# Two-layer diffusion trunk on one core: the key score matmuls of an expert unit placed one per slot, and four diagonal buffers

## The chip, the core and the metric

One core of one Trainium2 chip runs the whole kernel. The number that counts is the device time of one execution in microseconds (us), the median of several runs. The engines are TensorE (PE, with its weight loads listed as PEld), VectorE (DVE), ScalarE (ACT), GpSimd (POOL, which here issues the gathers) and SyncE (SP, which issues the other loads); 16 DMA engines move the data.

## What is computed

Two layers, each a mixer (a chunkwise mLSTM and a neighbourhood attention) followed by an expert stage. The change touches the expert stage alone. Cut to that:

```python
def _peer(u, wq, sub_keys, up, down):
    def block(ub):                                   # 128 tokens
        q = (ub @ wq).reshape(tb, PEER_HEADS, 2, PEER_DKEY // 2)
        s1 = jnp.einsum('thd,hnd->thn', q[:, :, 0], sub_keys[:, 0])
        s2 = jnp.einsum('thd,hnd->thn', q[:, :, 1], sub_keys[:, 1])
        t1, i1 = lax.top_k(s1, PEER_TOPK)            # 16 of 128
        t2, i2 = lax.top_k(s2, PEER_TOPK)
        ...
        top, pos = lax.top_k(cand, PEER_TOPK)        # 16 of 256 sums
        g = jax.nn.softmax(top.astype(jnp.float32), axis=-1)...
        act = jax.nn.gelu(jnp.einsum('td,tkd->tk', ub, up[eidx]))
        return jnp.einsum('tk,tkd->td', g * act, down[eidx])
```

For each token and each of 8 heads, 16 experts are picked; of each, one row of `up` and one of `down` (1024 floats each) are fetched. Layer 0 does this for 768 tokens (6 tiles of 128), layer 1 for 512 (4 tiles).

## The kernel before

**Tiles, units and slots.** The expert stage runs over tiles of 128 tokens, one token per partition. A *unit* is one head of one tile; a tile has 8 units (h = 0 to 7), so there are 48 units in layer 0 and 32 in layer 1. A unit has 16 *slots* (k = 0 to 15), one per picked expert. The engines work on these slots as a pipeline, joined by counting semaphores:

- POOL (`gather`, L1174) issues one indirect DMA per slot: 128 rows of 8 KB, the `up` row and the `down` row of the expert side by side, into one of 8 ring buffers (`RING = 8`, L45). The gather for a ring buffer waits on `L.slot_done`, which PE raises when it has weighed the slot that held the buffer 8 slots earlier. For each half unit it also waits on `L.idx_ready`.
- DVE (`unit`, from L1564) waits for the rows, forms the dot product with the token's vector (L1571), and ACT applies gelu to it (L1081). After the dot of slot k+1, DVE builds for slot k a 128x128 diagonal matrix of gate times activation (`make_diag`, L1562).
- PE (`weigh`, L834 to L836) multiplies that diagonal with the `down` half of the ring buffer, two matmuls of 512 columns, accumulating over all 128 slots of a tile in two PSUM banks (`ps[0]`, `ps[1]`). The trace shows each fp32 matmul as two, so a weighing has four entries of L836.

**The diagonal buffers.** `diag` has two buffers, k % 2. `make_diag` for slot k therefore waits until `L.slot_done` says that slot k-2 has been weighed.

**Routing, ahead of time.** `LEAD = 2`: during unit n, DVE picks the experts of unit n+2 (`route`, L1493 to L1541, three steps per slot, finished by k = 11). It reads key scores from PSUM bank 2, which PE fills: in its unit n, before the weighing of slot `KEY_AT = 8`, PE issues all eight key score matmuls (256 columns, one per 128 of the contraction; `key_scores`, L802 to L809, L808 in the trace, 16 entries) of the unit three ahead. They wait on `L.route_read`, that is until DVE has read the bank's previous content, and raise `L.key_mm`, for which `route` waits at the start of unit n+1. ACT's `keep_uT`, before it overwrites the transposed tokens, waits for the last `L.key_mm` of the tile.

**Tile changes.** At the end of a tile PE closes the accumulation (`close`, L889), ACT copies it out (L1108), and PE opens the next one (L861). DVE does the residual and layer norm of the tile just ended in the first two units of the next tile (`settle`, steps at k = 2, 4, 6, 8, 10 of unit 0 and at k = 1, 3, 5, 7 of unit 1; L1604 to L1623) and prepares the tile after it in unit 2 (`modulate`). In the first tile of a layer PE also computes folded key weights (`fold`), with its key scores at slot 11; those units (`folding_unit`) keep their key scores in one place.

The order on each engine is the order of the code; nothing is rearranged by a scheduler. The lines of `weigh` and of the two waits:

```python
e.wait_ge(sem("L.diag_ready"), n + (k + 1))                       # L834, PE
...diag[:, k % 2, :], ring[k % RING][:, D + hf * 512:D + (hf + 1) * 512]...
e.wait_ge(sem("L.slot_done"), un * UN + (k - 1))                  # L1561, DVE
e.wait_ge(sem("L.slot_done"), un * TOPK + (k + 1 - RING))         # L1192, POOL
```

## Time and profile before

| | |
|---|---|
| median of 3 runs | 4533.48 us (4533.02 to 4533.63) |
| profiled execution, its own time | 4533.35 us |
| its span, first to last instruction | 4531.2 us |
| expert stage, layer 0 / layer 1 | about 697 to 2665 us / 3239 to 4510 us of the span |
| busy: PE, DVE, POOL, ACT | 84%, 71%, 34%, 18% of the span |
| mean DMA rate over the span | 328 GB/s |

The stretches of the expert stage are told apart by their lines: L836 is PE's weighing, L808 the key scores, L1571 the dot product, L1562 the diagonal, L1174 the gather. A shift of the whole between span and time is 2.15 us, at start and end. A row's bracket says how long its engine stood idle before it and what released it.

### The profile page before, as it was taken

What the parts mean: (1) busy time and instruction counts of PE and PEld (TensorE: products, weight loads), DVE (VectorE), ACT (ScalarE), POOL (GpSimd) and SP (SyncE); (2) the same over time, 40 slices, a digit from 0 to 9 for tenths busy, and PEclk for the clock granted to TensorE, in tenths of its full rate; (3) what the DMA queues carried; (4) which work ended last, traced back from release to release, by engine and by line L of the source; (5) the groups of instructions that cost most, each with busy time, mean ns of one, the idle gap of its engine ahead of it and who ended that gap; (6) DMA issues with size and microseconds to landing.
All of it is one profiled execution on the core that took longest, in us unless ns stands there. A gap on an engine that the chain in (4) does not pass through costs nothing.

```text
span 4531.2 us, 46775 instructions
## 1 busy us (share of the span) xinstructions
PE 3799.6 (84%) x11600; PEld 1792.0 (40%) x11600; DVE 3214.8 (71%) x8355; ACT 805.8 (18%) x2178; POOL 1550.5 (34%) x1425
## 2 busy tenths in 40 slices
PE   7998798887888888888888869988988888788886
PEld 3435554433333333333333335455543333333332
DVE  3106757788888878888888752085888888888885
ACT  2002421111111111111111121033221111111111
POOL 1100104444444444444444410011344444444442
PEclk8998999999999999999999999989999999999999
DMA  7632128999999999999999961123799999999998
GB/s 276 218 113 63 66 112 362 421 415 396 421 418 401 422 416 394 421 402 395 422 405 413 419 241 56 54 79 122 325 421 408 402 419 421 384 417 422 398 421 336
DMA packets 243589, 1486.11 MB, mean 328 GB/s; under 512 B 24960, under 2 KB 49792, under 8 KB 72688
## 3 DMA queue, kind: packets, MB, share of 16 engines
q0 software_dynamic: 191232, 1385.58, 74.7%
q1 hardware_dynamic: 52208, 98.79, 6.3%
q8 instruction: 62, 1.02, 0.1%
q14 instruction: 87, 0.71, 0.0%
HBM read 1477.87 MB, written 2.21 MB: 327 GB/s over the span
## 4 chain that ended last, share of the span: by engine, by line
PE 37%; DVE 21%; DMA 20%; issue 16%; POOL 3%; DVEq 1%; ACT 1%; SPq 0%; POOLq 0%; ACTq 0%; PEldq 0%
DMA arena<-in_updown,arena 18%; PE psum L836 13%; PE psum L808 6%; PE psum L643 4%; PE psum L658 3%; PE psum L778 3%; DVE arena L1562 3%; DVE arena L1571 2%; POOL arena L1174 2%; PE psum L663 2%; DVE arena L1531 1%; DVE arena L1536 1%; DVE arena L1534 1%; PE psum L692 1%; PE psum L733 1%
## 5 line engine op out<-in xcount | busy, mean ns | idle before, releaser
L836 PE MATMUL psum<-arena 128*128 128x512 f32 x5120 | 2429.6, 613 | 529.9 <-DVE arena L1562 529.3
L1174 POOL DMA_INDIRECT arena<-in_updown,arena x1280 | 1460.9, 1141 | 2050.9 <-PE psum L836 1635.0
L1571 DVE CUSTOM_DVE_ANT_0 arena<-arena 128x1024 bf16<-128x1024 f32 x1280 | 1566.5, 1224 | 364.6 <-DMA arena<-in_updown,arena 322.3
L836 PEld LDWEIGHTS psum<-arena 128*128 128x128 f32 x5120 | 919.6, 191 | 1958.9 <-DVE arena L1562 1137.9
L1081 ACT ACTIVATE arena<-arena 128x1 f32<-128x1 f32 x1280 | 258.9, 203 | 2694.0 <-DVE arena L1571 2688.5
L1562 DVE TENSOR_SCALAR arena<-CN,arena 128x128 f32<-128x128 f32 x1280 | 445.3, 348 | 185.4 <-PE psum L836 156.8
L808 PE MATMUL psum<-arena 128*128 (+1 forms) x1280 | 292.2, 382 | 5.6 <-DVE arena L1468 5.6
L808 PEld LDWEIGHTS psum<-arena 128*128 128x128 f32 x1280 | 244.7, 192 | 72.3 <-issue 42.6
L1168 POOL TENSOR_TENSOR arena<-arena 128x256 f32<-128x256 f32 x64 | 49.7, 806 | 613.5 <-DMA arena<-in_bias 613.5
L643 PE MATMUL psum<-arena 128*128 128x512 f32 (+1 forms) x672 | 238.3, 511 | 2.4 <-DMA arena<-in_w_in 2.4
L643 PEld LDWEIGHTS psum<-arena 128*128 128x128 f32 x672 | 127.4, 193 | 117.9 <-issue 106.9
L658 PE MATMUL psum<-arena 128*128 128x512 f32 x352 | 154.2, 595 | 0.0
L778 PE MATMUL psum<-arena 128*128 128x512 f32 x320 | 140.8, 598 | 1.1 <-DVEq L441 1.1
L1081 ACT ACT_TABLE_LOAD x86 | 110.3, 1283 | 1.5
L1571 DVE DVE_READ_ACCUMULATOR2_ANT arena<- 128x1 f32 x1280 | 105.4, 82 | 0.0
L733 PE MATMUL psum<-CN,arena 128*128 128x128 f32 x288 | 51.4, 308 | 62.7 <-DVE arena L1429 62.5
L658 PEld LDWEIGHTS psum<-arena 128*128 128x128 f32 x352 | 66.0, 190 | 87.7 <-issue 85.2
L1069 ACT ACT_TABLE_LOAD x78 | 100.1, 1283 | 2.2
L692 PE MATMUL psum<-arena 128*128 128x129 f32 x624 | 91.8, 309 | 8.7 <-DVE arena L1360 5.4
L692 PEld LDWEIGHTS psum<-arena 128*128 128x128 f32 x624 | 84.4, 218 | 34.9 <-issue 15.5
L778 PEld LDWEIGHTS psum<-arena 128*128 128x128 f32 x320 | 61.0, 192 | 74.6 <-issue 74.4
L678 PE MATMUL psum<-arena 64*128 64x512 f32 x96 | 66.1, 796 | 27.9 <-DVE arena L1360 26.3
(195 smaller groups left out, 2569.5 us busy)
## 6 DMA issues: line engine op xcount, KB each, us to landing
arena<-in_ada_w POOLq DMA_DIRECT2D x40, 1024.0 KB, 5.5
arena<-in_updown,arena POOLq DMA_INDIRECT x1280
arena<-in_wq SPq DMA_DIRECT2D x16, 1024.0 KB, 18.3
arena<-in_w_in SPq DMA_DIRECT2D x6, 2048.0 KB, 10.1
arena<-in_w_in SPq DMA_DIRECT2D x24, 512.0 KB, 4.1
arena<-in_ada_w SPq DMA_DIRECT2D x4, 2048.0 KB, 14.3
arena<-in_bias SPq DMA_DIRECT2D x16, 512.0 KB, 3.9
arena<-in_w_out SPq DMA_DIRECT2D x2, 4096.0 KB, 12.8
```

The costliest lines, as they stand in the source:

```text
L643: mm = e.matmul(bank[:, 0:width], wch[:, c % 3, k, :], uT[:, k, cols], start=(k == 0), stop=(k == KD - 1))
L658: mm = e.matmul(bank[:], uT[:, k, i * P:(i + 1) * P], wtok[:, s, k, :], start=(k == 0), stop=(k == KD - 1))
L692: mm = e.matmul(bank[:, d * (DV + 1):(d + 1) * (DV + 1)], WD2[h % 2][:, d, at(i, j):at(i, j) + P], vml[:, i, h, :], start=(i == src[0]), s ...
L733: mm = e.transpose(bank[:, a * P:(a + 1) * P], prob[:, n % JOB_SLOTS, a * P:(a + 1) * P], ident)
L778: mm = e.matmul(ps[2 * (m % 2) + hf][:], mixT[:, k, (t0 + m) * P:(t0 + m + 1) * P], wo[:, k, hf * 512:(hf + 1) * 512], start=(k == 0), sto ...
L808: mm = e.matmul(bank[:, 0:2 * NKEY], uTs[:, k, :], wk_heads[:, bass.ds(h, 1), :, k, :].rearrange("p a f n -> p (a f) n"), start=(k == 0), ...
L836: mm = e.matmul(ps[hf][:], diag[:, k % 2, :], ring[k % RING][:, D + hf * 512:D + (hf + 1) * 512], start=False, stop=False, skip_group_chec ...
L1069: e.activation(gate_all[:, bass.ds(slot * TOPK, TOPK)], gate_all[:, bass.ds(slot * TOPK, TOPK)], ACT.Exp).then_inc(sem("L.gexp"), 1)
L1081: e.activation(acts[:, k:k + 1], dots[:, k:k + 1], ACT.Gelu_apprx_tanh).then_inc(sem("L.act_done"), 1)
L1174: e.indirect_dma_start(ring[k % RING], None, updown, bass.IndirectOffsetOnAxis(ap=idx16[:, k:k + 1], axis=0)).then_inc(sem(f"rows{k % RING ...
L1562: e.tensor_scalar(diag[:, k % 2, :], ident, acts[:, k:k + 1], gate_all[:, bass.ds(slot * UN + k, 1)], ALU.mult, ALU.mult).then_inc(sem("L. ...
L1571: e.tensor_tensor_reduce(prod[:, k % 2, :], ring[k % RING][:, 0:D], u, 1.0, 0.0, ALU.mult, ALU.add, dots[:, k:k + 1]).then_inc(sem("L.dot_ ...
```

## The change

The eight key score matmuls of a unit no longer stand together before the weighing of slot 8. One stands before the weighing of each of slots 5 to 12. The wait for `L.route_read` stands before the first. `diag` has four buffers, and `make_diag` for slot k waits for the weighing of slot k-4. The folding units of a layer's first tile keep their key scores together at slot 11; they share the four diagonal buffers.

```diff
-KEY_AT = 8
+KEY_AT = 5
+DIAGS = 4
...
-        diag = r(2, P)
+        diag = r(DIAGS, P)
...
+                def key_score(h, bank, k):
+
+                    mm = e.matmul(bank[:, 0:2 * NKEY], uTs[:, k, :], wk_heads[:, bass.ds(h, 1), :, k, :].rearrange("p a f n -> p (a f) n"),
+                                  start=(k == 0), stop=(k == KD - 1), skip_group_check=True)
+                    if k == KD - 1:
+                        mm.then_inc(sem("L.key_mm"), 1)
...
-                        mm = e.matmul(ps[hf][:], diag[:, k % 2, :], ring[k % RING][:, D + hf * 512:D + (hf + 1) * 512],
+                        mm = e.matmul(ps[hf][:], diag[:, k % DIAGS, :], ring[k % RING][:, D + hf * 512:D + (hf + 1) * 512],
...
-                        if k == KEY_AT and key_head is not None:
-                            key_scores(un + LEAD + 1, key_head, ps[2], un + LEAD + 2)
+                        if key_head is not None and KEY_AT <= k < KEY_AT + KD:
+                            if k == KEY_AT:
+                                e.wait_ge(sem("L.route_read"), un + LEAD + 2)
+                                e.sem_inc(sem("pe_token"), 1)
+                            key_score(key_head, ps[2], k - KEY_AT)
...
-                        if not (isinstance(un, int) and un * UN + k <= 1):
-                            e.wait_ge(sem("L.slot_done"), un * UN + (k - 1))
-                        e.tensor_scalar(diag[:, k % 2, :], ident, acts[:, k:k + 1], gate_all[:, bass.ds(slot * UN + k, 1)], ALU.mult, ALU.mult).then_inc(sem("L.diag_ready"), 1)
+                        if not (isinstance(un, int) and un * UN + k < DIAGS):
+                            e.wait_ge(sem("L.slot_done"), un * UN + (k + 1 - DIAGS))
+                        e.tensor_scalar(diag[:, k % DIAGS, :], ident, acts[:, k:k + 1], gate_all[:, bass.ds(slot * UN + k, 1)], ALU.mult, ALU.mult).then_inc(sem("L.diag_ready"), 1)
```

On PE, in the loop over the units of a later tile, before the change, from the weighing of slot 7 (L836) over the key scores (L808) to that of slot 8:

```order
L836 MATMUL psum<-arena 128x512 [waits L.diag_ready]
L836 MATMUL psum<-arena 128x512
L806 REGISTER_ALU
L808 ISA [waits L.route_read]
L808 MATMUL psum<-arena 128x256
...
L834 REGISTER_ALU
L836 MATMUL psum<-arena 128x512 [waits L.diag_ready]
```

The same loop after the change, from the end of the weighing of slot 4 (L840 is now the weighing, L806 the key score):

```order
L840 MATMUL psum<-arena 128x512
L850 REGISTER_ALU
L806 ISA [waits L.route_read]
L806 MATMUL psum<-arena 128x256
L838 REGISTER_ALU
L840 MATMUL psum<-arena 128x512 [waits L.diag_ready]
L840 MATMUL psum<-arena 128x512
L806 ISA
L806 MATMUL psum<-arena 128x256
```

Each key score matmul now stands ahead of a wait for a diagonal, and the wait for the bank three slots earlier than it did.

On DVE, in a looped unit, the dot product of slot 2 and the diagonal of slot 1 before the change:

```order
L1571 ISA arena<-arena 128x1024 [waits L.route_read,rows2]
L1571 ISA arena 128x1
L1559 REGISTER_ALU
L1562 ISA [waits L.slot_done,L.act_done]
L1562 TENSOR_SCALAR arena<-CN,arena 128x128
```

and after it:

```order
L1579 ISA arena<-arena 128x1024 [waits L.route_read,rows2]
L1579 ISA arena 128x1
L1567 REGISTER_ALU
L1569 REGISTER_ALU [waits L.act_done]
L1570 ISA [waits L.slot_done]
L1570 TENSOR_SCALAR arena<-CN,arena 128x128
```

Two diagonals of each looped unit, those of slots 1 and 2, need one more register instruction for the value of the wait. Nothing else on DVE moves, and nothing on ACT, POOL and SP.

## Rows read from the trace of the kernel before

**Rows 1.** The page: the gathers' queue (packets, MB, share), and the chain by line.

```profile
q0 software_dynamic: 191232, 1385.58, 74.7%
...
DMA arena<-in_updown,arena 18%; PE psum L836 13%; PE psum L808 6%; PE psum L643 4%; PE psum L658 3%; PE psum L778 3%; DVE arena L1562 3%; DVE arena L1571 2%; POOL arena L1174 2%; PE psum L663 2%; DVE arena L1531 1%; DVE arena L1536 1%; DVE arena L1534 1%; PE psum L692 1%; PE psum L733 1%
```

**Rows 2.** Busy time by window: both expert stages, and one stretch of ordinary units.

```profile
core 0: us, PE busy (x) PEld busy (x) DVE busy (x) ACT busy (x) POOL busy (x), PEclk, DMA share, GB/s
697.00:2665.00 1968.00, 1641.28 (x4033) 720.38 (x4032) 1610.69 (x4258) 317.88 (x962) 876.79 (x765) 0.99 1.00 411
3239.00:4510.00 1271.00, 1063.26 (x2624) 466.76 (x2623) 1031.69 (x2723) 203.86 (x621) 557.41 (x494) 0.99 1.00 412
1504.00:1625.00 121.00, 100.56 (x243) 43.51 (x242) 99.15 (x268) 19.32 (x60) 54.95 (x48) 1.00 1.01 421
```

**Rows 3.** PE in order of time, ordinary units: start, us, line, count, idle before.

```profile
1502.48 1.98 PE L836 MATMUL psum<-arena 128*128 128x512 f32 x4 [0.90 <-DVE arena L1562]
1504.30 3.62 PE L808 MATMUL psum<-arena 128*128 x16
1507.75 10.59 PE L836 MATMUL psum<-arena 128*128 128x512 f32 x24
...
1542.51 1.98 PE L836 MATMUL psum<-arena 128*128 128x512 f32 x4 [0.90 <-DVE arena L1562]
```

**Rows 4.** The same on PE in unit 0 of the third tile.

```profile
1372.87 5.40 PE L836 MATMUL psum<-arena 128*128 128x512 f32 x8 [2.06 <-DVE arena L1562]
...
1381.67 1.98 PE L836 MATMUL psum<-arena 128*128 128x512 f32 x4 [0.77 <-DVE arena L1562]
1383.49 3.62 PE L808 MATMUL psum<-arena 128*128 x16
1386.94 13.90 PE L836 MATMUL psum<-arena 128*128 128x512 f32 x32
```

**Rows 5.** DVE there.

```profile
1383.76 0.34 DVE L1562 TENSOR_SCALAR arena<-CN,arena 128x128 f32<-128x128 f32 x1
...
1388.93 0.35 DVE L1562 TENSOR_SCALAR arena<-CN,arena 128x128 f32<-128x128 f32 x1 [2.22 <-PE psum L836]
```

**Rows 6.** POOL there.

```profile
1384.46 1.58 POOL L1174 DMA_INDIRECT arena<-in_updown,arena  x1 [1.81 <-PE psum L836]
1389.65 1.58 POOL L1174 DMA_INDIRECT arena<-in_updown,arena  x1 [3.60 <-PE psum L836]
```

**Rows 7.** Busy time by window there.

```profile
1388.00:1390.00 2.00, 2.00 (x6) 0.81 (x5) 1.06 (x2) 1.75 (x3) 0.35 (x1) 1.00 0.94 356
1390.00:1392.00 2.00, 2.00 (x6) 0.90 (x5) 1.77 (x4) 0.20 (x1) 1.70 (x2) 1.00 0.52 156
```

**Rows 8.** Windows of 17 us from the key scores: first, last of 8 units 0; 8 units 1.

```profile
1057.00:1074.00 17.00, 17.00 (x49) 8.93 (x47) 13.02 (x34) 7.26 (x14) 9.66 (x8) 1.00 0.85 311
...
4216.00:4233.00 17.00, 17.00 (x49) 8.93 (x47) 12.38 (x33) 7.27 (x14) 9.88 (x8) 1.00 0.87 315
...
1099.00:1116.00 17.00, 17.00 (x49) 8.93 (x47) 12.22 (x30) 4.20 (x10) 9.17 (x8) 1.00 0.95 361
...
4258.00:4275.00 17.00, 17.00 (x49) 9.12 (x48) 11.90 (x32) 4.40 (x11) 8.26 (x8) 1.00 0.99 388
```

**Rows 9.** The same window in a unit without layer norm work.

```profile
1338.00:1355.00 17.00, 16.54 (x47) 8.63 (x46) 11.86 (x28) 4.20 (x10) 9.61 (x7) 1.00 0.99 399
```

**Rows 10.** The two looped tile starts, windows up to the key scores.

```profile
2010.00:2041.00 31.00, 22.92 (x42) 7.97 (x41) 25.87 (x69) 2.91 (x11) 9.93 (x9) 0.89 0.93 357
3858.00:3889.00 31.00, 21.23 (x42) 7.57 (x41) 26.60 (x69) 2.91 (x11) 9.17 (x9) 0.94 0.94 358
```

**Rows 11.** DVE in the first of these.

```profile
2013.50 0.69 DVE L1630 COPY arena<-arena 128x1024 f32<-128x1024 f32 x1 [5.69 <-issue]
```

**Rows 12.** Granted clock in unit 0 of the third tile, windows.

```profile
1372.00:1374.00 2.00, 1.13 (x2) 0.63 (x3) 1.90 (x8) 0.20 (x1) 1.36 (x1) 0.82 1.01 420
1374.00:1376.00 2.00, 2.00 (x3) 0.62 (x2) 1.97 (x5) 0.20 (x1) 0.00 (x0) 0.50 1.03 430
```

More of the change, by code:

```diff
@@ L801, in turn_u, with key_scores @@
                     mm.then_inc(sem("L.uT_mm"), 1)
-                def key_scores(unit, h, bank, reads):
-                    if reads is not None:
-                        e.wait_ge(sem("L.route_read"), reads)
+                def key_score(h, bank, k):
[3 more added lines that the diff above has]
+                        mm.then_inc(sem("L.key_mm"), 1)
+                def key_scores(h, bank):
                     for k in range(KD):
-                        mm = e.matmul(bank[:, 0:2 * NKEY], uTs[:, k, :], wk_heads[:, bass.ds(h, 1), :, k, :].rearrange("p a f n -> p (a f) n"),
-                                      start=(k == 0), stop=(k == KD - 1))
-                    mm.then_inc(sem("L.key_mm"), 1)
+                        key_score(h, bank, k)
                 def first_scores(h):
```

5 lines of the change are left out of this document (3 added, 2 removed).

## The prediction

> **What bounds the kernel now.** I began with the page. Its chain of waits by line gives PE's key score line, L808, 6% of the span, more than any line of DVE [rows 1]. Read alone, that promises 0.06 x 4531 = about 270 us for getting the key scores out of the way. The next view forbids it. The windows over the expert stage [rows 2] show a DMA share of 1.00 in both layers. In ordinary units the DMA engines move 421 GB/s at a share of 1.01 while PE is busy 100.6 of 121 us, DVE 99.2 and POOL 55: the DMA engines are the one resource with nothing left. A unit there takes 1542.51 - 1502.48 = 40.0 us, or 2.50 us per slot [rows 3], and no order of PE's work can beat that. The bytes that the gathers move (1385.6 MB in their queue [rows 1]) are the same after the change.
>
> So the question is only where the DMA engines fall below 421 GB/s. Over the stages they run at 411 and 412 [rows 2]. The loss is 1968 x (1 - 411/421) = 46.7 us in layer 0 and 1271 x (1 - 412/421) = 27.2 us in layer 1: **73.9 us in all, the ceiling of any gain here.** A window's rounding of half a GB/s makes that 74 plus or minus 4.
>
> Where is it lost? Look at the windows of 17 us that begin with the eight key scores [rows 8]. In the eight units 0 that follow a tile change they read 311, 334, 318, 319, 320, 311, 321 and 315 GB/s (first and last shown), mean 318.6: 17 x (1 - 318.6/421) = 4.13 us each, 33.1 us together. In the eight units 1 they read 361, 367, 361, 351, 371, 401, 390 and 388, mean 373.8: 1.91 us each, 15.3 together. The two looped tile starts lose 31 x (1 - 357/421) and 31 x (1 - 358/421) = 9.3 us before their key scores [rows 10]; there DVE stands for 5.69 us on nothing that the profile names, before the first instruction of the tile [rows 11], and the change does not touch that. What is left, 73.9 - 33.1 - 15.3 - 9.3 = 16.2 us, is spread over the other units in pieces such as 17 x (1 - 399/421) = 0.9 us, again right behind the key scores [rows 9].
>
> **How the key scores come to cost DMA time.** Follow unit 0 of the third tile. Layer norm work makes DVE slow in its first ten slots, so PE is late. It weighs slot 7 at 1381.67, spends 1383.49 to 1386.94, 3.45 us, on the key scores, then weighs the eight other slots without a gap at 13.90/8 = 1.74 us each [rows 4]. The diagonal of slot 8 was built at 1383.76 and ready 0.34 later [rows 5]: its weighing could have begun at 1384.1 and began at 1386.94. POOL's gathers wait for weighings. One is issued at 1384.46, the next only at 1389.65 [rows 6], 5.2 us apart where the DMA engines eat one in 2.50. They run dry: 356, then 156 GB/s [rows 7]. In ordinary units the same block costs nothing, because PE is not already late there.
>
> **The change part by part.**
>
> *The key scores, spread.* The same 16 entries, 3.45/8 = 0.43 us per slot in slots 5 to 12. In an ordinary slot PE weighs for 1.74 of 2.50 us, so 0.76 is idle and the 0.43 fits in; PE is never late and DVE is what it waits for. Cover: PE's idle time at the wait for a diagonal. In unit 0 of a tile the scores of slots 5 to 7 fall into idle stretches (0.77 us before slot 7 [rows 4]) and cost nothing. The score of slot 8 ends at 1383.49 + 0.43 = 1383.9, so slot 8 is weighed from 1384.1, 2.8 us earlier. From there a slot takes 1.74 + 0.43 = 2.17 us up to slot 12: slot 9 is 2.4 earlier, slot 10 2.0, slot 11 1.5, slots 12 to 15 1.1. The gather that waited until 1389.65, 5.2 us behind its predecessor, comes at about 1386.9, 2.4 us behind it, and those after it 2.17 apart, under the 2.50 that the DMA engines need. So the queue, thin as it is, no longer runs dry. It stays thin, since DVE's lag from the layer norm is still there. What a thin queue costs is bounded by rows: nothing in most ordinary units (421 [rows 2]), 0.9 in some [rows 9], and by a straight line in PE's lateness 1.9. (The block makes PE 3.45 - 0.76 = 2.7 us late in ordinary units, where almost nothing is lost. In this unit 0 the key scores begin 45 us after those of the unit before, at 1383.49 [rows 4] and about 1338 [rows 9], where 40.0 would be on time: 5.0 late, and 7.7 behind the block, with 4.1 lost. After the change 7.7 - 2.8 = 4.9 stay.) I take 1.5 in units 0, with ends 0.3 and 2.3, and 0.5 in units 1, with ends 0 and 1.2. Gain: 8 x (4.13 - 1.5) = 21.0 and 8 x (1.91 - 0.5) = 11.3 us. Of the 16.2 us in other units I take two thirds, 10.8; ends 5 and 15.
>
> *Four diagonal buffers.* They end DVE's waits for PE, 2.22 us at 1388.93 in the example [rows 5]. On the path to the gathers stands the weighing, not the diagonal, and PE has no gap in that stretch [rows 4], so by themselves they release no gather earlier: 0 in units 0. Their worth is that DVE enters the next unit with less lag; ends 0 and 1 us per tile change, and it is included in the 0.5 for units 1.
>
> *What is given back.* Before, each stall of the DMA engines gave DVE and PE time to catch up. Now lag of unit 0 is carried into unit 1, at most the 1.1 to 1.5 us that slots 12 to 15 are still late. I charge 0.5 us for each of eight tile changes, 4 us; ends 0 and 9.
>
> *The waits that move.* The wait for `L.route_read` stands at slot 5 instead of 8; DVE raises it after the dot of slot 1, and PE cannot weigh slot 5 before DVE has done the dot of slot 6, so it is met: 0. `L.key_mm` comes four slots later, at slot 12. `route` needs it only after the first dot of the next unit, and with four buffers the diagonal of slot 15 already needs slot 11 weighed; what can remain is one key score, 0.43 us, with PE fed meanwhile: 0. ACT's `keep_uT` waits for the tile's last one behind the gelu of slot 15; three to four weighings, 5 to 7 us, cover its copies. DVE's two more register instructions per looped unit matter only in the 16 units where DVE is full; their price is not in the rows and lies under the shortest DVE entries, some 0.1 us each: 0 to 3 us, taken 1. In the first tile of each layer the folding units keep their block, and nothing is gained.
>
> *Sum:* 21.0 + 11.3 + 10.8 - 4 - 1 = **38 us**. Against the execution's own 4533.35 us (0.13 from the median 4533.48) that is **4495 us**.
>
> **The rivals.**
>
> *The stall goes, and more with it.* If the queue's reserve decides as a threshold, all of 33.1 + 15.3 + 16.2 = 64.6 us goes: 4469 us. For it: slot 8 is weighed 2.8 us earlier, and the gathers never come slower than 2.50. Against it: ordinary units with a lateness of only 2.7 us lose 0.9 us at times [rows 9], so a thin queue does cost something. Chance 8%.
>
> *DVE is the cause.* The layer norm puts DVE 5 us behind, and this lag, not PE's block, may empty the ring; the block is then only where it becomes visible. The key scores' move gives only what is lost in other units, 5 to 10 us, and a few from units 1: 4533 - 12 = 4521 us; between 4512 and 4530. For it: the loss is 4.1 us behind a tile change and next to nothing elsewhere with the same block. Against it: nine us before the block the rate there is still 420 to 430 [rows 12], with DVE already late, and the gap between two gathers is the block. Chance 13%.
>
> *No effect that can be measured*, because the slower catching up (2.17 for 1.74 us) and the carried lag give all back: within 9 us of 4533. Chance 5%.
>
> *Slower: the clock.* The granted clock in the expert stages is 0.99 to 1.00 [rows 2], and falls to its lower level, 1.2 GHz, for short stretches after a gap of PE such as the 2.06 us before 1372.87, where two weighings took 5.40 us instead of 3.6 [rows 4, 12]. The change takes away PE's dense stretch of 10.59 us in every unit [rows 3] and leaves a gap in each slot. If it is that stretch that keeps the clock up, PE goes to 1.2 GHz often. A unit needs 16 x 1.74 + 3.45 = 31.3 us of PE at full clock; it becomes the bound when more than (40.0 - 31.3)/31.3 = 28% of that runs at half clock. At 35% a unit takes 42.2 us, 2.2 more, over some 74 units 165 us: 4700 us. Against it: slots 0 to 7 of ordinary units are without dense work already, for 20 us, at a clock of 1.00. Chance 4%. The Trainium skill speaks for this rival (TensorE: Matmul & The Clock Gate, A second HAM failure mode: psum-queue depth-cycling): a kernel that went round its PSUM banks left PE idle briefly between groups of matmuls, and its clock swung between the two levels. By that rule the time is the 4700 us above; the ordinary units of this trace, with such gaps and a granted clock of 1.00, do not bear it out.
>
> **How the numbers follow.** The forecast, 4495 us, has 70%. Its own ends: the gains at their lowest are 8 x 1.8 + 8 x 0.7 + 5 = 25, less 9 and 3, 13 us, which all at once is unlikely; half of that shortfall gives 4508. At their highest, 8 x 3.8 + 8 x 1.9 + 15 = 60.6, 4473. The range takes the forecast whole, from 4473, and reaches into the DVE rival up to 4520; left out are the threshold case, half of the DVE rival, no effect and slower. A measurement of this kernel tells 0.2%, 9 us, from no change. Faster by more than that: the forecast (70), the threshold (8), and most of the DVE rival (8), 86%. Within: the rest of that rival and no effect, 10%. Slower: 4%.
>
> **What would show it.** On PE, L808 in eight pairs between weighings, with no stretch of 16. In the windows behind slot 8: at least 380 GB/s in units 0 of a tile (318.6 before) and 405 in units 1 (373.8), over both stages 416 to 417. Ordinary units at 421 and 40.0 us as before. POOL: no 5.2 us between gathers. DVE: waits for PE nearly gone. The two stands of 5.7 us are still there. It is wrong if units 0 stay near 320 GB/s with the gathers evenly spaced (then DVE's lag is the cause), or if the granted clock in ordinary units falls below 0.97.

## The result and the profile after

The changed kernel takes **4523.77 us** (median of 9 runs, 4519.87 to 4528.76) beside 4533.63 us for the kernel before (9 runs on the same chip). The ratio is 0.9975, 95% interval [0.9965, 0.9985]: 9.9 us faster, where 38 were forecast (4495, range 4473 to 4520). The profiled execution took 4522.77 us with a span of 4520.8. Of the runs below one is left out of its kernel's figure, a run of e3 in a slower state (4571.44 us at a granted clock of 0.88).

The page of the changed kernel, chain by line and the groups that the change touches (L840 weighs, L806 is a key score, L1570 builds a diagonal, L1579 takes the dot product):

```profile
DMA arena<-in_updown,arena 28%; PE psum L840 12%; PE psum L644 4%; PE psum L659 3%; PE psum L779 3%; DVE arena L1570 3%; PE psum L806 2%; DVE arena L1579 2%; PE psum L664 2%; DVE arena L1539 1%; DVE arena L1544 1%; PE psum L693 1%; DVE arena L1542 1%; PE psum L734 1%; PE psum L592 1%
...
L1579 DVE CUSTOM_DVE_ANT_0 arena<-arena 128x1024 bf16<-128x1024 f32 x1280 | 1568.2, 1225 | 519.9 <-DMA arena<-in_updown,arena 487.2
...
L1570 DVE TENSOR_SCALAR arena<-CN,arena 128x128 f32<-128x128 f32 x1280 | 444.9, 348 | 18.3 <-ACT arena L1089 16.1
```

The key scores fell from 6% of the chain to 2%, and DMA rose from 18% to 28% [rows 1]. DVE no longer waits for PE ahead of a diagonal: 18.3 us of idle time, now for ACT, where the same group of the kernel before lost 185.4 us, 156.8 of them to PE:

```profile
L1562 DVE TENSOR_SCALAR arena<-CN,arena 128x128 f32<-128x128 f32 x1280 | 445.3, 348 | 185.4 <-PE psum L836 156.8
```

The waits that the change set out to remove are gone, and what DVE waits for now is data.

PE in unit 0 of the third tile in order of time, from the weighing of slot 8:

```profile
1382.71 1.98 PE L840 MATMUL psum<-arena 128*128 128x512 f32 x4
1384.53 0.59 PE L806 MATMUL psum<-arena 128*128 x2
1384.96 1.88 PE L840 MATMUL psum<-arena 128*128 128x512 f32 x4
...
1387.11 1.88 PE L840 MATMUL psum<-arena 128*128 128x512 f32 x4
```

From slot 8 on a slot takes 1387.11 - 1384.96 = 2.15 us, against 2.17 in the forecast [rows 4]. POOL there:

```profile
1380.42 0.94 POOL L1182 DMA_INDIRECT arena<-in_updown,arena  x1 [2.30 <-PE psum L840]
1383.02 1.58 POOL L1182 DMA_INDIRECT arena<-in_updown,arena  x1 [1.66 <-PE psum L840]
1385.52 1.96 POOL L1182 DMA_INDIRECT arena<-in_updown,arena  x1 [0.92 <-PE psum L840]
1387.78 1.45 POOL L1182 DMA_INDIRECT arena<-in_updown,arena  x1 [0.30 <-issue]
1389.80 0.94 POOL L1182 DMA_INDIRECT arena<-in_updown,arena  x1 [0.57 <-issue]
```

The gap of 5.2 us between gathers [rows 6] has gone; they come 2.0 to 2.6 us apart. The windows of 17 us from the key score of slot 8 read so, the first of the eight units 0, then the first of the eight units 1, and last both expert stages:

```profile
1057.00:1074.00 17.00, 16.76 (x44) 7.90 (x42) 14.37 (x38) 7.36 (x15) 10.59 (x8) 1.00 0.96 373
...
1098.00:1115.00 17.00, 16.32 (x44) 7.92 (x43) 13.40 (x35) 4.41 (x12) 9.43 (x8) 1.00 1.01 420
...
697.00:2665.00 1968.00, 1655.07 (x4039) 712.47 (x4037) 1611.66 (x4264) 319.68 (x966) 831.29 (x765) 0.99 1.00 411
3239.00:4510.00 1271.00, 1072.12 (x2614) 460.87 (x2612) 1024.71 (x2704) 204.02 (x620) 525.06 (x490) 0.99 0.99 409
```

In these windows nearly all of the forecast came: the units 0 read 373, 353, 360, 365, 383, 386, 390, 386, mean 374.5 (318.6 before [rows 8]), and the units 1 read 420, 405, 422, 422, 408, 423, 421, 424, mean 418.1 (373.8 before). That is 8 x (4.13 - 17 x (1 - 374.5/421)) = 8 x (4.13 - 1.88) = 18.0 us and 8 x (1.91 - 0.12) = 14.3 us, 32 together. But the stages did not follow; the second even reads 409 (the fixed windows hold a little of what comes behind the shorter stage, which is why the tables below follow the tile changes instead). So some two thirds of a local gain was given back elsewhere. Windows that follow each of the eight tile changes (from PE's last operation for the old tile, L889 before, L897 after) find the place. Loss against 421 GB/s, us, summed over the eight:

```
us from the tile change   -20..0   0..25   25..45   45..110   110..290    sum
before                      2.3     7.8     36.2      13.3       2.6      62.3
after                       0.9    30.2     18.9       0.6       0.4      51.0
```

What the change was for, it did: 36.2 to 18.9 and 13.3 to 0.6. But **22.4 us came back in the first 25 us behind the tile change**, a stretch that the change touches only at its end. One of the eight tile changes, the looped one of layer 1, has 7.1 us of it (3.0 us lost before, 10.1 after): there DVE stands for 10.59 us where it stood for 5.65 in the kernel before. The other seven have 15.3 us. The third tile change in both kernels, before first:

```profile
1355.00:1380.00 25.00, 19.29 (x39) 7.30 (x39) 21.95 (x61) 2.48 (x10) 8.47 (x8) 0.93 1.01 423
```

and after:

```profile
1355.00:1380.00 25.00, 18.50 (x43) 7.29 (x41) 21.81 (x58) 2.54 (x11) 8.26 (x8) 1.00 0.99 397
```

DVE, PE and POOL do nearly the same work in both, and both kernels pause their gathers there for the same 6.68 us, since PE must wait for the old tile's sums to be copied out (the rows are of the changed kernel; before, the pause is from 1357.52 to 1364.20):

```profile
1356.00 0.94 POOL L1182 DMA_INDIRECT arena<-in_updown,arena  x1 [0.78 <-PE psum L840]
1362.68 1.34 POOL L1182 DMA_INDIRECT arena<-in_updown,arena  x1 [5.74 <-PE psum L840]
```

The same pause cost nothing before (423 GB/s) and costs 25 x (1 - 397/421) = 1.4 us now. So something must differ ahead of the pause, and what the trace shows to differ is the DMA engines' reserve. The trace holds the moment at which each of the sixteen DMA engines reports its part of a gather. Before the change the first and the last of the sixteen reports lie 2.5 us apart on average, after it 4.1; in the eight gathers ahead of a tile change 2.9 and 5.2. That is where the experiments go.

### The profile page after: what moved, and what is told of

It reads as the page before. It is cut to its first block, busy times and chain, and to the rows that moved or that the text cites. A ratio compares the mean times of both kernels' runs of the same rounds, so it can differ in the third digit from the quotient of the medians.

```text
span 4520.8 us, 46835 instructions
## 1 busy us (share of the span) xinstructions
PE 3821.9 (85%) x11600; PEld 1780.2 (39%) x11600; DVE 3207.4 (71%) x8355; ACT 804.8 (18%) x2178; POOL 1477.1 (33%) x1425
## 4 chain that ended last, share of the span: by engine, by line
PE 33%; DMA 30%; DVE 20%; issue 14%; POOL 1%; DVEq 1%; ACT 1%; SPq 0%; POOLq 0%; ACTq 0%; PEldq 0%
DMA arena<-in_updown,arena 28%; PE psum L840 12%; PE psum L644 4%; PE psum L659 3%; PE psum L779 3%; DVE arena L1570 3%; PE psum L806 2%; DVE arena L1579 2%; PE psum L664 2%; DVE arena L1539 1%; DVE arena L1544 1%; PE psum L693 1%; DVE arena L1542 1%; PE psum L734 1%; PE psum L592 1%
## 5 line engine op out<-in xcount | busy, mean ns | idle before, releaser
L840 PE MATMUL psum<-arena 128*128 128x512 f32 x5120 | 2480.0, 612 | 496.9 <-DVE arena L1570 492.6
L1182 POOL DMA_INDIRECT arena<-in_updown,arena x1280 | 1386.8, 1083 | 2112.2 <-PE psum L840 1769.7
L1579 DVE CUSTOM_DVE_ANT_0 arena<-arena 128x1024 bf16<-128x1024 f32 x1280 | 1568.2, 1225 | 519.9 <-DMA arena<-in_updown,arena 487.2
L840 PEld LDWEIGHTS psum<-arena 128*128 128x128 f32 x5120 | 904.2, 190 | 1765.6 <-DVE arena L1570 1066.7
L1570 DVE TENSOR_SCALAR arena<-CN,arena 128x128 f32<-128x128 f32 x1280 | 444.9, 348 | 18.3 <-ACT arena L1089 16.1
L806 PE MATMUL psum<-arena 128*128 (+1 forms) x1280 | 367.3, 383 | 5.6 <-DVE arena L1476 5.6
L806 PEld LDWEIGHTS psum<-arena 128*128 128x128 f32 x1280 | 246.5, 193 | 266.6 <-issue 259.9
L659 PE MATMUL psum<-arena 128*128 128x512 f32 x352 | 154.2, 595 | 0.0
L779 PE MATMUL psum<-arena 128*128 128x512 f32 x320 | 139.1, 593 | 1.1 <-DVEq L442 1.1
L1579 DVE DVE_READ_ACCUMULATOR2_ANT arena<- 128x1 f32 x1280 | 105.5, 82 | 0.0
## 6 DMA issues: line engine op xcount, KB each, us to landing
arena<-in_wq SPq DMA_DIRECT2D x16, 1024.0 KB, 18.3
arena<-in_w_in SPq DMA_DIRECT2D x6, 2048.0 KB, 10.3
```

The costliest lines, as they stand in the source:

```text
L659: mm = e.matmul(bank[:], uT[:, k, i * P:(i + 1) * P], wtok[:, s, k, :], start=(k == 0), stop=(k == KD - 1))
L779: mm = e.matmul(ps[2 * (m % 2) + hf][:], mixT[:, k, (t0 + m) * P:(t0 + m + 1) * P], wo[:, k, hf * 512:(hf + 1) * 512], start=(k == 0), sto ...
L806: mm = e.matmul(bank[:, 0:2 * NKEY], uTs[:, k, :], wk_heads[:, bass.ds(h, 1), :, k, :].rearrange("p a f n -> p (a f) n"), start=(k == 0), ...
L840: mm = e.matmul(ps[hf][:], diag[:, k % DIAGS, :], ring[k % RING][:, D + hf * 512:D + (hf + 1) * 512], start=False, stop=False, skip_group_ ...
L1182: e.indirect_dma_start(ring[k % RING], None, updown, bass.IndirectOffsetOnAxis(ap=idx16[:, k:k + 1], axis=0)).then_inc(sem(f"rows{k % RING ...
L1570: e.tensor_scalar(diag[:, k % DIAGS, :], ident, acts[:, k:k + 1], gate_all[:, bass.ds(slot * UN + k, 1)], ALU.mult, ALU.mult).then_inc(sem ...
```

## The experiments

Two theories were on the table for the first four. **LAG** is nearest to the forecast: the gathers come late behind a tile change because PE and DVE are late. **SKEW**: the sixteen DMA engines drift apart while they are all busy, the slowest sets the long-run rate, and the time lost behind a tile change is mostly that drift paid back.

### One half of the change at a time

e1 takes the spread alone (after with two buffers):

```diff
-DIAGS = 4
+DIAGS = 2
```

> The changed kernel with two diagonal buffers again; only the key scores are spread. Two theories of where the expected 38 us stayed. LAG: what the ring loses behind a tile change is set by how late VectorE is there (layer norm and the copy-out of the accumulators), and TensorE's block of key scores only adds to it. SKEW: the 16 DMA engines drift out of step (one gather's landings spread over 2.5 us before, over 4 to 7 us in the changed kernel), the fast ones run dry first, and what shows as loss behind a tile change is that drift being paid back, whatever the order of PE. Both say that the spread carries the whole gain and the buffers none: ratio to before 0.9975, between 0.9965 and 0.9990, some 4524 us. If the buffers matter, this one is near 1.000.

Measured: 4520.0 us, ratio 0.9969 [0.9957, 0.9981]. e2 takes the four buffers alone, with the block of key scores left at slot 8:

```diff
-        diag = r(2, P)
+        diag = r(DIAGS, P)
...
-                            e.wait_ge(sem("L.slot_done"), un * UN + (k - 1))
+                            e.wait_ge(sem("L.slot_done"), un * UN + (k + 1 - DIAGS))
```

> Four diagonal buffers, but the eight key scores together before slot 8 as before. LAG and SKEW: the gathers wait for weighings, which the block delays as before, so 4531 to 4534 us, ratio 0.999 to 1.000. If the buffers carry the gain, 4524.

Measured: 4533.29 us, ratio 0.9997 [0.9989, 1.0006]. The spread carries the gain, and the buffers none that can be measured, much as the forecast had it.

### Without the layer norm's work

e3 (after) and e4 (before) cut the expert stage's layer norm to 1 to 16 columns, so their results are not the reference's. One of the changed lines:

```diff
-                        lc.link(e.tensor_tensor(xt, ysb, ln2r[:, 1, :], ALU.add))
+                        lc.link(e.tensor_tensor(xt[:, 0:16], ysb[:, 0:16], ln2r[:, 1, 0:16], ALU.add))
```

> The changed kernel with the layer norm behind each expert tile cut to 1 to 16 columns of 1024 (left out in effect; the same instructions and waits, each short). The result is not the reference's. VectorE is then no longer late in units 0 and 1; the copy-out wait of 2.2 us and the two stands of 5.7 us stay. LAG: the 4 to 5 us lost behind each of eight tile changes go, 25 to 32 us: 4492 to 4499 us (ratio about 0.991), and ordinary units stay at 421 GB/s. SKEW: the drift has to be paid somewhere; less than 15 us go, 4509 us or more (ratio over 0.9945), and stretches in the middle of a tile fall below 419 GB/s. The work at the very end of each layer is shorter too, 2 x 5 us in both cases, which comes off both figures.

> The kernel before with the same layer norm cut. The result is not the reference's. LAG: units 0 and 1 become ordinary units, which lose 0 to 1.4 us behind their key scores; 33 + 15 us fall to some 10: 4495 us, less 10 for the ends of the layers. SKEW: about the time of the kernel before less 15 to 25 us, ends included, and within 0.2% of the changed kernel with the same cut.

Measured: 4500.60 us, 0.9927 [0.9915, 0.994], and 4504.26 us, 0.9935 [0.9922, 0.9948]. Two things follow. Without DVE's extra work the order of the key scores is worth nothing that can be measured (3.7 us, the runs and the intervals overlap): the block costs only where the norm has made DVE late. And neither theory has both: e3 fell between LAG's 4492 to 4499 and SKEW's 4509, close to LAG's end, and e4 far above LAG's 4485 and some 5 us below SKEW's 4509 to 4519, though within 0.2% of e3, as SKEW had it.

### The layer norm moved, not removed

e5 (after) and e6 (before) move the layer norm's steps to the slots in which `route` has finished:

```diff
-SETTLE_FIRST = (2, 4, 6, 8, 10)
-SETTLE_REST = (1, 3, 5, 7)
-MODULATE_AT = (2, 4)
-SQRT_AT = 13
+SETTLE_FIRST = (11, 12, 13, 14, 15)
+SETTLE_REST = (12, 13, 14, 15)
+MODULATE_AT = (12, 13)
+SQRT_AT = 15
```

> The changed kernel with the layer norm steps of the expert stage moved within the units: the settling steps of a tile's unit 0 from slots 2 to 10 to slots 11 to 15, those of the other units from slots 1 to 7 to slots 12 to 15, modulate from 2 and 4 to 12 and 13, the square root to slot 15. Nothing is left out. LAG (the DMA engines fall back behind a tile change because DVE is late there): the layer norm no longer stands on top of route's work, DVE is late by less, and the gain is at most what e3 without the norm showed within the tiles, about 21 us less the 10 us of shorter layer ends, so 11 us: 4509 to 4517. SKEW (the sixteen DMA engines drift apart over a tile and the time behind a tile change is that drift paid back): lateness only chooses the place at which the drift is paid: 4518 to 4526. A third: the steps queue up at the tile's end and make DVE later than before: slower, 4527 to 4540.

> The kernel before with the same move of the layer norm steps as e5. It tells whether the block of key scores costs anything once DVE's extra work lies elsewhere. LAG: the block at slot 8 meets a DVE on time and costs nothing, so the time equals e5's within 3 us, 4509 to 4520. SKEW: it equals e5's too, but at 4518 to 4526. My forecast's own mechanism (the block empties the queue by itself, and the norm only adds): it stays 10 us or more above e5, 4528 to 4536.

Measured: 4516.71 us, 0.9961 [0.9947, 0.9974], and 4517.92 us, 0.9965 [0.9952, 0.9979]. Equal again. Moving DVE's steps in the kernel before gives 16 us by the ratio (4535.37 us was the kernel before in this comparison) without touching PE's order. So the block does not empty the queue by itself, as the expectation of e6 put it (4528 to 4536). The forecast's text was more careful than that sentence: it had the block cost nothing where PE is not already late, and e4 and e6 bear this out. e5 and e6 lie in LAG's ranges and outside SKEW's, e5 by 1.3 us and e6 by 0.1, which is less than their runs differ among themselves, so they do not decide between the two.

### ACT's copy moved

e7 puts ACT's copy out of the old tile's sums behind the second gelu of the next tile's unit 0, in place of ahead of the first:

```diff
...
+                        if k == TAKE_AT and settled is not None:
+                            take(settled)
...
```

> The changed kernel with ACT's copy out of the tile's accumulators, which stands ahead of the first gelu of the next tile and makes DVE wait 2.17 us for it, moved behind the second gelu. LAG: eight tile changes lose up to 2.17 us less each, at most 17 us, and I expect half, 4512 to 4518. SKEW: within 3 us of the changed kernel, 4518 to 4526. A third: PE cannot begin the next tile's accumulation before the banks are copied out, so PE becomes later by as much as DVE gets earlier: no gain or a loss, 4522 to 4535.

Measured: 4515.75 us, 0.9961 [0.9948, 0.9975], in LAG's range. e8 has both e5's and e7's edits; its expectation is from after e9 and names a new theory:

> The changed kernel with both the layer norm steps at slots 11 to 15 (e5) and ACT's copy of the accumulators behind the second gelu (e7). Nothing is left out. A new theory, FETCH, stands beside LAG now: in the run with the short dot product fifteen of the sixteen DMA engines land a gather within 1 to 2 us of each other and one lands 5 to 9 us behind, and its distance grows by 1.0 us each time that a packet of instructions (queue 14 of the page, 8 KB) is fetched, about seven times per 128 gathers. The slowest DMA engine, the one that also fetches instructions, sets the rate: 318.3 us for 128 gathers and 1.0 us for each such fetch. FETCH puts the floor of this kernel at e9's 4506, so the two gains of 7 and 8 us do not add up: 4508 to 4514. LAG adds them: 4506 to 4511.

Measured: 4516.98 us, 0.9961 [0.9947, 0.9974]. Gains of 7 and 8 us over the changed kernel make 7 together. They do not add up, against LAG's 4506 to 4511, but e8 is also above FETCH's 4514, by 3 us.

### DVE never late: the run that broke the ceiling

e9 is the changed kernel with a dot product that costs DVE 0.2 us in place of 1.2:

```diff
-                            e.tensor_tensor_reduce(prod[:, k % 2, :], ring[k % RING][:, 0:D], u, 1.0, 0.0, ALU.mult, ALU.add, dots[:, k:k + 1]).then_inc(sem("L.dot_done"), 1)
+                            e.tensor_tensor_reduce(prod[:, k % 2, 0:64], ring[k % RING][:, 0:64], u[:, 0:64], 1.0, 0.0, ALU.mult, ALU.add, dots[:, k:k + 1]).then_inc(sem("L.dot_done"), 1)
```

> The changed kernel with the dot product of every slot taken over 64 of its 1024 columns (the rest of the dot product is left out). DVE then has over a microsecond to spare in each slot and is never late in the expert stage, the gathers and all their bytes are unchanged, and PE needs 2.17 us of 2.50. LAG: with DVE on time the DMA engines run at 421 GB/s throughout, so all of the 50 us that the changed kernel still loses go, and some 10 us at the layer ends as well: 4460 to 4475. SKEW: 128 gathers still take 322 to 324 us, not the 318.8 that 421 GB/s would give, since the slowest DMA engine sets the long-run rate: 4490 to 4505. The rate in short stretches stays 421 to 424 and falls somewhere in each tile although no engine but the DMA engines has work waiting.

Measured: 4506.22 us, 0.9937 [0.9924, 0.9951]. LAG's 4460 to 4475 is out by 31 us; SKEW's 4490 to 4505 by 1.2. Ordinary units of e9, where the kernel before read 421 [rows 2], and who DVE waited for in that window:

```profile
1504.00:1625.00 121.00, 105.07 (x243) 42.28 (x243) 54.68 (x267) 19.17 (x59) 45.93 (x49) 1.00 1.01 414
```

```profile
DVE arena L1579 <- DMA arena<-in_updown,arena: 60.3, 48, 2.0
```

DVE is busy 54.7 of 121 us and waits for data before each of its 48 dot products. In this stretch no engine is late, and the DMA engines, at a busy share of 1.01, deliver **less** than with a late DVE. So 421 GB/s is not what they can hold.

The reports of e9's sixteen DMA engines show why. For each gather, worked out from the trace's landing events: the first report, and how far behind it the 14th, 15th and 16th come (us); between them the packets that queues 8 and 14 moved.

```
gather  first report   14th  15th  16th
 276     1398.63        1.7   1.7   6.6
 277     1401.12        1.6   1.7   7.6
         1406.66  queue 14, 8192 bytes, 0.33 us
 290     1433.42        1.6   1.7   7.6
         1435.23  queue 8, 16384 bytes, 1.02 us
 291     1435.90        1.6   3.2   7.6
 292     1438.39        1.6   3.2   7.6
 293     1440.87        1.6   3.2   8.6
         1447.69  queue 14, 8192 bytes, 0.33 us
 309     1481.55        1.1   2.3   7.7
 310     1484.04        1.1   2.3   8.6
         1490.27  queue 14, 8192 bytes, 0.33 us
```

Fourteen or fifteen engines keep together, 2.49 us per gather, and **one is far behind**. Its distance stays the same to 0.1 us for ten and more gathers, and then steps up by 1.0. Each step belongs to a packet of queue 14: gather 277's last report is at 1401.12 + 7.6 = 1408.7, the first one behind the packet of 1406.66; gather 293's at 1440.87 + 8.6 = 1449.5, the first one behind the packet of 1447.69; gather 310's at 1492.6, the first behind 1490.27. Over all of e9's expert stages the last report of a gather comes 2.485 us behind that of the gather before (median), and 3.44 where a packet of queue 14 starts between the two (62 cases, mean 3.23). So it is no steady drift of unlike engines. One of the sixteen, it follows, also fetches instructions, and a fetch mostly puts it 1.0 us behind, though the packet itself takes 0.33. Averaged over a stage, the third-last report of a gather comes 1.2 to 1.4 us behind the first in every kernel here; only the last one differs, 2.5 us in the kernel before and 6.2 in e9. With eight slots in the ring the fifteen cannot run ahead of the one for ever: from then on they wait for it, and the rate is its rate. I call this **FETCH**.

### The price of a fetch

Every run's page has the line for queue 14. e10 and e10b add instructions to e9's DVE program that cost it only spare time (e10b has 4 in place of 8):

```diff
...
+                            for x in range(8):
+                                e.memset(pad[:, 8 * k + x:8 * k + x + 1], 0.0)
...
```

> e9 (the changed kernel with the dot product over 64 of 1024 columns, the rest left out) with eight memsets of one column to an unused place behind every slot's dot product: 128 DVE instructions more per unit, so about twice as many, and some 0.5 us of DVE's spare time per slot. No byte of data, no wait and no gather changes. FETCH: the packets in queue 14 rise from 88 by 50 to 110 (if they carry DVE's program), each costs the last DMA engine 1.0 us, 4556 to 4616. If DMA engines drift for another reason, or queue 14 is not DVE's program: as e9, 4504 to 4510, since DVE has the time to spare.

> As e10 with four memsets per slot in place of eight, for a second dose: 64 DVE instructions more per unit. FETCH: 25 to 55 packets more in queue 14, and half of e10's loss, 4531 to 4561; above all the time stays on the line of 1.0 us per additional packet. Otherwise 4504 to 4510.

Measured: e10 4587.79 us, 1.0117 [1.0101, 1.0132]; e10b 4534.96 us, 1.0 [0.999, 1.0009]. Queue 14 on the page of each (packets, MB, share of sixteen engines), e9 first:

```profile
q14 instruction: 88, 0.72, 0.0%
```

e10b:

```profile
q14 instruction: 115, 0.93, 0.1%
```

e10:

```profile
q14 instruction: 163, 1.34, 0.1%
```

27 more packets cost 28.7 us, 75 more cost 81.6: **1.06 and 1.09 us per packet**. The packets are not in proportion to the instructions (64 and 128 more per unit), presumably since longer loops are fetched again on their way round, and the time follows the packets. That queue 14 carries DVE's program is shown by the same runs: nothing but DVE's program grew. DVE was not the bound in e10's ordinary units, the same as above: there it is busy 59.7 us of 121 and waits 54.2 for data.

```profile
1504.00:1625.00 121.00, 104.19 (x240) 41.76 (x240) 59.66 (x640) 18.96 (x58) 45.34 (x48) 1.00 1.00 410
```

Over the whole of e10 there is a rival: DVE's stands on nothing that the profile names add up to 74 us, against 20 in e9. In e10b they are 21, as in e9, and its price per packet is the same. In e10 too the last reports come 3.45 us apart where a packet lies between them and 2.48 elsewhere (medians), so the rival can have at most a small part.

The Trainium skill says of this (Runtime: NRT & Kernel Launch, Instruction fetch mechanics) that the sequencer fetches its program ahead through a DMA queue of its own, so that crossing a block's boundary is mostly hidden. For DVE that holds in these ordinary units, where it waits for data and not for its program; for a DMA engine with no time to spare it does not, and the measured 1.06 to 1.09 us decide.

### Fewer fetches

e11 is e8 with DVE's unit 2 taken into the loop over units. e14 and e15 are the changed kernel and the kernel before with two loops of DVE made one, and nothing else:

```diff
-                        with e.Fori(3, PH - LEAD) as h:
+                        with e.Fori(3, PH if more else PH - LEAD) as h:
                             unit(t, h, h - 1, h - LEAD, True, iter(()), ())
-                        with e.Fori(PH - LEAD, PH) as h:
-                            unit(t, h, h - 1, h - LEAD, more, iter(()), ())
+                        if not more:
+                            with e.Fori(PH - LEAD, PH) as h:
+                                unit(t, h, h - 1, h - LEAD, False, iter(()), ())
```

e13 is e11 with that edit too.

> e8 with DVE's unit 2 of every tile taken into the loop over units (the next tile's input is prepared in unit 1, at slots 14 and 15, the layer norm's last four steps there at slots 10 to 13). DVE's program loses one written-out unit of about 125 instructions per tile, nothing is left out of the work. FETCH: one packet of queue 14 less per tile, 8 to 12 in all, so 1.0 us less per tile: 8 to 12 us below e8, 4498 to 4505, below e9's floor. LAG: no less than e8, since unit 1 is fuller: 4506 to 4516.

> The changed kernel with one edit: in every tile but a layer's last, DVE's two loops over units (3 to 5, and 6 and 7) are one loop over 3 to 7, so that one written-out unit less is fetched per tile. Nothing is left out. FETCH: one packet of queue 14 less in each of eight tiles, 88 to about 80, at 1.0 to 1.1 us each (the price that e9 with 27 and 75 more packets gave): 7 to 9 us below the changed kernel, 4513 to 4517. LAG and every theory in which only the engines' waits count: no change, 4520 to 4526, since the same instructions run in the same order.

> The kernel before with the same edit as e14. FETCH: the DMA engine that fetches loses 8 us less here too, but the block and the layer norm still empty the queue behind a tile change, and that time is partly the same time: 4525 to 4530, a smaller gain than in e14 or the same. Without FETCH: 4532 to 4536. It also tells what the spreading is worth over a lower floor: 10 to 14 us between this run and e14.

> e11 (unit 2 in the loop, layer norm late, copy of the accumulators late) with DVE's two loops over units made one as in e14: two written-out units less per tile than the changed kernel. FETCH: some 8 packets less than e11's 80, 7 to 9 us below e11's 4506.7: 4497 to 4500, the fastest here. LAG: 4504 to 4510.

```
                                    us      ratio to before [95%]      queue 14   compared with
e11 unit 2 looped                 4506.66   0.9937 [0.9924, 0.9951]       80      e8, 91: -10.3 us
e14 after, one loop               4508.24   0.9941 [0.9928, 0.9955]       79      after, 88: -15.5 us
e15 before, one loop              4531.27   0.9991 [0.9982, 1.0]          80      before, 87: -3.3 us
e13 e11 with one loop             4495.53   0.9914 [0.99, 0.9927]         70      e11, 80: -11.1 us
```

e11 and e13 give 0.9 and 1.1 us per packet. e11 ended 1.7 us above FETCH's range, since e8, from which it was counted, had ended 3 above its own; as a number 4506.66 also lies in LAG's 4506 to 4516, but LAG had it no faster than e8, and it is 10.3 us faster. e13 ended 1.5 us below FETCH's range and is out of LAG's. e14 is out of LAG's range by 12 us and 4.8 us below FETCH's: it gave more than its packets, and one possible cause can be seen. At the two looped tile starts DVE stands on nothing that the profile names [rows 11], while the packets of queue 14 come 5.0 us apart (3846.9, 3851.9 and 3856.9 in the changed kernel). In the profiled execution of the changed kernel the second of these stands was 10.59 us,

```profile
3853.87 0.69 DVE L1638 COPY arena<-arena 128x1024 f32<-128x1024 f32 x1 [10.59 <-issue]
```

and in that of e14 it was 5.76:

```profile
3838.82 0.70 DVE L1638 COPY arena<-arena 128x1024 f32<-128x1024 f32 x1 [5.76 <-issue]
```

The stand is 5.7 or 10.6 us in other kernels too (10.52 in e2's profile, 5.75 in e1's), with one packet of queue 14 in it or two. Whether its length belongs to a kernel or to one execution no run tells, so it is open how much of the 15.5 us it explains. e15 landed between FETCH's 4525 to 4530 and the 4532 to 4536 without it; its interval, 0 to 8 us faster, has room for all of its seven packets and for no gain at all, so the median of 3.3 us settles little. Between e15 and e14 lie 23.0 us where 10 to 14 were expected, the same surplus of e14.

One table puts all the kernels together. A gather moves 128 rows of 8 KB, 1.0486 MB; at the 421 to 422 GB/s of the good stretches that is 2.487 us (e9's gathers 269 to 291 took 54.66 us, 2.485 each). "Excess" is the time from the 24th gather's last report to the 1270th's, without the break between the layers (there the 800th's last report begins it again), less 2.487 us for each of the 1214 gathers. "Fetches" are the packets of queue 14 in the same stretches.

```
                            excess us   fetches   the rest
before                         88.2        62        26
e15 before, one loop           82.5        55        27
e2  buffers only               84.9        63        22
e6  before, norm late          70.5        66         5
e4  before, no norm            67.0        62         5
after                          75.6        63        13
e1  spread only                74.1        62        12
e3  after, no norm             67.7        63         5
e7  copy later                 67.6        62         6
e5  norm late                  66.7        65         2
e8  both                       70.5        66         5
e14 after, one loop            58.0        54         4
e11 e8, unit 2 looped          58.9        56         3
e13 e11, one loop              45.4        45         0
e9  short dot                  63.0        63         0
e10b 4 memsets per slot        89.0        88         1
e10 8 memsets per slot        138.8       136         3
```

In the three kernels in which DVE has time to spare, with 63, 88 and 136 fetches, the excess in us is the number of fetches to within 3, and e11 and e13 with 56 and 45 have come down to that line (the 2.487 alone is good to plus or minus 2). The line is not the price of a packet throughout. In every one of these stretches 5.24 MB of other loads (queue 1) pass as well, which at 1.0486 MB in 2.487 us would take 12.4 us, an estimate; for the 63 packets of e9 that leaves 51 us, 0.8 each on average. About 1.0 is what one packet more costs (75.8 us for 73 more from e9 to e10), and the 3.44 in place of 2.485 shows it for most packets; why some are cheaper is open.

LAG has its share as well, the last column, what a kernel has above the line: 26 us in the kernel before, 13 after the change. **Both theories hold in part, and neither alone**: the order of work had 26 us to give, not 74, and the change took half. The forecast's 74 counts every byte and so leaves out the 12.4 us of the other loads: 88.2 - 12.4 = 75.8 is nearly the same loss, some 50 of it the fetches'.

This also goes far to explain the 22.4 us that came back. The last engine's distance grows by 1.0 with each fetch until the other fifteen run dry and wait. Before the change they ran dry at the block; that was where the lag was paid back, so that the distance was only 2.9 us ahead of a tile change. With the block gone it grows to 5.2, and the pause of 6.68 us between gathers at the tile change then finds fifteen engines with less queued. The records bear this out. When POOL issues its last gather ahead of a pause of 6.68 us, the gathers of which 14 engines have not yet all reported number 5.6 on average before the change (5 tile changes with such a pause) and 4.7 after it (6), while on the last engine 6.0 are open in both. e14, with a distance of 3.9 us, 5.0 gathers and 9 packets fewer, loses 17.6 us in those 25 us in place of 30.2; 5.4 of that difference stand at the tile change with the long stand. What the pause costs for each gather less was not tried by itself, so that step stays argued.

## Why the prediction was wrong

**The bound: named rightly, sized wrongly.** The forecast took "421 GB/s at a share of 1.01" for what the DMA engines can hold and called the 73.9 us below it "the ceiling of any gain here". This is the step that failed. 421 is their rate while the engine that fetches is allowed to fall behind. Over both stages its fetches, 62 to 66 in every order of the work that leaves DVE's program as long as it is, keep some 50 of the 74 us. For the order of work the ceiling was some 26 us.

**The block: nearly as forecast in the windows behind it.** "I take 1.5 in units 0" measured 1.88 and "0.5 in units 1" 0.12: 18.0 and 14.3 us for the 21.0 and 11.3. Slots of 2.15 us, no gap of 5.2 in unit 0, DVE's waits for PE gone, two stands left: all as written, but for one of the stands, 10.59 us in place of 5.7. Of the signs that it named, the units 1 passed 405, the units 0 missed 380 by 5.5, and the stages at 411 and 409 missed their 416 to 417. "The queue, thin as it is, no longer runs dry" came true only in part: between 1384 and 1396 the lowest stretch of 2 us reads 303 GB/s where it read 156, but the whole window from 1382 to 1399, with its gathers evenly spaced, reads 353.

**What is given back: the wrong carrier.** The charge of 4 us was for DVE's and PE's lag carried into unit 1. None is seen there (0.6 us lost from 45 to 110 us behind the change). What was carried was the DMA engines' own, into the next tile change. This term of the sum, 4 us with 9 as its upper end, measured 22.4, of which 7.1 stand at the one tile change where DVE stood for 10.59 us.

**The other units' 10.8 us** could not be gained as a sum beside the rest: a stretch that gets faster lets the last engine fall further behind, and it is paid for later. Term by term the measured sum is 18.0 + 14.3 - 22.4 = 9.9 us. That this meets the 9.9 between the medians so exactly is luck: the two profiled executions are 10.6 us apart, and the windows of the table are rounded by up to 3 us in all.

**Buffers at 0**: not contradicted by e2, whose interval leaves room for 5 us. **The clock** did not fall: the stages read 0.99 as before, and the ordinary units 1.00 (the column ahead of the DMA share),

```profile
1504.00:1625.00 121.00, 102.29 (x242) 42.74 (x241) 98.79 (x270) 19.37 (x60) 51.66 (x49) 1.00 1.01 420
```

so the short gaps in each slot did no harm, and the rule cited from the Trainium skill (TensorE: Matmul & The Clock Gate, A second HAM failure mode: psum-queue depth-cycling) is not borne out here either.

**The rivals.** "DVE is the cause" forecast 4521 us, which is within 3 us of the result, and that is mostly luck. It had the units 0 stay near 320 GB/s and the gain come from other units; the units 0 rose to 374.5 and gave 18.0 us. Half of its mechanism holds: DVE's layer norm is needed for the block to cost anything, by e4 and e6. But e9, with DVE no longer late, gained only 17.6 us over the changed kernel, so DVE's lag could not be the cause of 74 us. The rival that would have been right was on no list: that the unused 74 us were mostly not idle time of a queue but one engine's other work.

## What to carry to other kernels

A rate that holds for 100 us is not a ceiling for 2000: when all DMA engines are busy, look at the last of a transfer's sixteen reports, not at the mean, and count what else the engines carry. Where DMA is the bound, the length of the written-out program costs time, 1.0 to 1.1 us for each packet more here, even for an engine that stands idle for half of the time: making two loops one gave 15.5 us over the changed kernel (e14), more than the reordering itself, though only 3.3 [0 to 8] over the kernel before (e15). A gain read from windows around one stall is only a gain once the stretches behind and ahead of it have been summed too.

## What the runs showed of the hardware

- One of the sixteen DMA engines falls 1.0 us behind for most 8 KB packets of DVE's program (3.44 us in place of 2.485 between last reports in e9), while the packet is recorded at 0.33 us. Where the other 0.7 us go was not tried. The Trainium skill (Runtime: NRT & Kernel Launch, Instruction fetch mechanics) has blocks of 16 KiB; here queue 14 moves 8192 bytes at a time, and queue 8 16384. A packet of queue 8 put another engine 1.5 us (gather 291) or 0.9 us (gather 346 of e9) behind; there are some 20 of them in the stretches of the last table, and in these two cases that engine stayed ahead of the last.
- At the looped tile starts DVE stands, on nothing that the profile names, for 5.3 to 6.7 us or for 10.5 to 10.7. In six profiles (before, after, e1, e2, e14, e15) the stand in layer 1 has one packet of queue 14 in it or, where it is 10.5 us or more, two, 5.0 us apart, and ends 2.0 to 2.2 us behind the start of the last. That DVE waits there for its own program is read from this and was not tried.
- The fastest version that came out of this is e13: key scores spread, layer norm late, copy late, three written-out units of DVE's program made two and its two loops one. It takes 4495.53 us (4490.19 to 4497.55), 0.9914 [0.99, 0.9927] of the kernel before, and 28 us less than the changed kernel.
